# The tail of the S5 mixer: when the gated unit's fourth weight tile is loaded, where VectorE's first low part stands, and what TensorE turns in its wait

## The edit

SyncE's queue waits, ahead of the fourth tile of the gated unit, until both halves of the output products are done; the queue is in order, so the fifth tile also comes after that. TensorE no longer waits for all eight skip sums but for the first one, then makes 16 transposes of the identity into bank 0 (which nobody reads), and waits for the sixth sum. VectorE's first low part moves from behind the eighth skip sum to behind the sixth.

```diff
         def send_s5(sp, L):
             for i in range(8):
+                if i == NSLOT:
+                    sp.wait_ge(sem("s5_y_full"), 2)
                 send_plain(sp, (L, "glu", i), A["s5_w_glu"][0], (i % 2) * D + (i // 2) * TILE)
...
-            pe.wait_ge(sem("ys5_done"), 8)
+            pe.wait_ge(sem("ys5_done"), 1)
+            idle_turns(pe, 16, 0)
+            pe.wait_ge(sem("ys5_done"), 6)
             for i in range(8):
                 project(pe, (L, "glu", i), (x_high, x_low),
...
+            def rest_of_gelu(m):
+
+                pair = slice(2 * m, 2 * m + 2)
+                dve.wait_ge(sem("gelu_rounded"), m + 1)
+                dve.tensor_tensor(x_low[:, pair, :], y_s5[:, pair, :], x_high[:, pair, :].bitcast(F32),
+                                  ALU.subtract).then_inc(sem("gelu_split"), 1)
+
             for c in range(DC):
                 gh, q = divmod(c, 4)
                 dve.wait_ge(sem("yt_full"), gh + 1)
...
                     op0=ALU.mult, op1=ALU.add).then_inc(sem("ys5_done"), 1)
-            for m in range(4):
-                pair = slice(2 * m, 2 * m + 2)
-                dve.wait_ge(sem("gelu_rounded"), m + 1)
-                dve.tensor_tensor(x_low[:, pair, :], y_s5[:, pair, :], x_high[:, pair, :].bitcast(F32),
-                                  ALU.subtract).then_inc(sem("gelu_split"), 1)
+                if c == 5:
+                    rest_of_gelu(0)
+            for m in range(1, 4):
+                rest_of_gelu(m)
```

## What the kernel has to compute

```python
y = jnp.real(jnp.einsum('gcp,sbgp->sbgc', c, states)).reshape(seq, bsz, D_MODEL)
y = jnp.swapaxes(y, 0, 1) + d_skip.astype(f32) * h.astype(f32)
y = jax.nn.gelu(y).astype(h.dtype)
z = y @ w_glu + b_glu
z1, z2 = jnp.split(z, 2, axis=-1)
return z1 * jax.nn.sigmoid(z2)
```

## Baseline

| what | before |
|---|---|
| time, median of three | 1509.01 us |
| time of the profiled execution | 1512.72 us |
| its span | 1511.0 us |
| mean granted TensorE clock | 0.974 |
| TensorE busy | 1430.4 us (95%) |
| VectorE / ScalarE / GpSimd busy | 71% / 53% / 42% |
| chain that ended last: PE, DVE, ACT, issue | 76%, 17%, 3%, 2% |
| TensorE busy in 920 to 930 us, 930 to 940, 940 to 950, 950 to 960 | 10.00 us of 10.00 in each |
| instructions' own DMA queues | 99 packets of 1.62 MB and 33 of 0.27 MB in all |

### Its profile

The page is one execution under the profiler, slowest core; times in us unless marked ns, Lnnn a source line. Parts: engine busy times, 40 slices in busy tenths (PEclk is TensorE's granted clock), DMA queues, the critical chain, the costliest instruction groups (busy, mean ns, idle before and its releaser), DMA issues.

```text
span 1511.0 us, 33037 instructions
## 1 busy us (share of the span) xinstructions
PE 1430.4 (95%) x13742; PEld 1342.3 (89%) x13742; DVE 1067.8 (71%) x1596; ACT 804.5 (53%) x1326; POOL 634.6 (42%) x341
## 2 busy tenths in 40 slices
PE   7999999999999888999999678999999999999998
PEld 7888999989888777999988667999989988999988
DVE  6796798743485654798779984888755697697842
ACT  4557576543651333575653345576555457575642
POOL 5322365551004302386553642465554232355552
PEclk9999999999999997999999888999999999999999
DMA  5542455553434001366544013555565443355553
GB/s 167 168 140 95 156 170 194 168 199 108 137 114 140 4 3 58 114 196 198 185 160 155 2 44 92 166 176 191 166 197 158 140 140 112 118 190 173 189 175 105
DMA packets 212054, 210.10 MB, mean 139 GB/s; under 512 B 12098, under 2 KB 211058, under 8 KB 211922
## 3 DMA queue, kind: packets, MB, share of 16 engines
q1 hardware_dynamic: 210784, 206.65, 42.5%
q0 software_dynamic: 800, 1.46, 0.5%
q10 hardware_dynamic: 338, 0.10, 0.0%
HBM read 207.15 MB, written 1.05 MB: 138 GB/s over the span
## 4 chain that ended last, share of the span: by engine, by line
PE 76%; DVE 17%; ACT 3%; issue 2%; ACTq 0%; POOL 0%; DVEq 0%; POOLq 0%
PE psum L406 16%; PE psum L408 15%; PE psum L407 15%; PE psum L772 7%; PE psum L565 6%; PE psum L774 3%; DVE w_low L389 2%; DVE work L2504 2%; DVE work L2628 1%; DVE work L1266 1%; DVE x_low L517 1%; DVE work L1278 1%; PE psum L1636 1%; PE psum L1650 1%; ACT w_high L381 1%
## 5 line engine op out<-in xcount | busy, mean ns | idle before, releaser
L389 POOL TENSOR_TENSOR w_low<-ring,w_high 128x1024 fp32r<-128x1024 f32 (+1 forms) x185 | 458.0, 2476 | 714.9 <-ACT w_high L381 714.7
L406 PE MATMUL psum<-x_high,w_high 128*128 128x256 f32 x1856 | 533.5, 287 | 9.5 <-DVE w_low L389 5.9
L407 PE MATMUL psum<-x_low,w_high 128*128 128x256 f32 x1856 | 528.5, 285 | 0.0
L408 PE MATMUL psum<-x_high,w_low 128*128 128x256 f32 x1856 | 528.4, 285 | 0.0
L381 ACT ACTIVATE w_high<-ring 128x1024 fp32r<-128x1024 f32 (+1 forms) x368 | 377.1, 1037 | 214.6 <-PE psum L408 122.6
L389 DVE TENSOR_TENSOR w_low<-ring,w_high 128x1024 fp32r<-128x1024 f32 x183 | 302.6, 1654 | 155.0 <-ACT w_high L381 153.6
L406 PEld LDWEIGHTS psum<-x_high,w_high 128*128 128x128 f32 x1856 | 359.6, 194 | 14.7 <-issue 9.2
L407 PEld LDWEIGHTS psum<-x_low,w_high 128*128 128x128 f32 x1856 | 359.8, 194 | 1.1 <-issue 1.0
L408 PEld LDWEIGHTS psum<-x_high,w_low 128*128 128x128 f32 x1856 | 359.7, 194 | 0.0
L772 PE MATMUL psum<-inner,w_high 128*128 128x512 f32 x528 | 187.1, 399 | 1.5 <-DVE w_low L389 1.5
L883 DVE SCALAR_TENSOR_TENSOR work<-psum,par,work 128x255 f32<-128x255 f32 (+1 forms) x352 | 144.8, 472 | 46.0 <-ACT work L804 45.6
(11 more groups left out here) (327 smaller groups left out, 2185.1 us busy)
## 6 DMA issues: line engine op xcount, KB each, us to landing
ring<-in_ffn_w_up_dram SPq DMA_DIRECT2D x88, 1024.0 KB, 5.1
ring<-in_ffn_w_down_dram SPq DMA_DIRECT2D x32, 1024.0 KB, 5.0
ring<-in_dsa_w_in_dram SPq DMA_DIRECT2D x28, 1024.0 KB, 5.2
ring<-in_ffn_w_down_dram SPq DMA_DIRECT2D x16, 768.0 KB, 4.3
ring<-in_rwkv_w_rkv_dram SPq DMA_DIRECT2D x12, 1024.0 KB, 5.0
ring<-in_dsa_w_out_dram SPq DMA_DIRECT2D x8, 1024.0 KB, 5.0
ring<-in_s_w_glu_dram SPq DMA_DIRECT2D x8, 1024.0 KB, 5.5
ring<-in_rwkv_w_out_dram SPq DMA_DIRECT2D x4, 1024.0 KB, 4.9
```

Of the source, the lines that this page charges most:

```text
L389: eng.tensor_tensor(low, raw, high.bitcast(F32), ALU.subtract).then_inc(sem("w_split", b), 1)
L406: pe.matmul(out_, lhs[0], rhs[0], start=start, stop=False, skip_group_check=True)
L407: pe.matmul(out_, lhs[0], rhs[1], start=False, stop=False, skip_group_check=True)
L408: return pe.matmul(out_, lhs[1], rhs[0], start=False, stop=stop, skip_group_check=True)
```

## Measured

About level: a run takes 0.38% less time than it did.

| what | before | after |
|---|---|---|
| time, median of 8 runs each | 1508.66 us (1503.91 to 1512.5) | 1501.45 us (1499.79 to 1506.03) |
| ratio, 95% interval | | 0.9962 (0.9946 to 0.9978) |
| the profiled execution, its span | 1512.72, 1511.0 us | 1504.81, 1503.0 us |
| mean granted clock | 0.974 | 0.978 |

The change takes 7.2 us off the median; the interval puts the gain between 0.22% and 0.54%. Here is the timeline of the kernel after, 896 to 919 us, that answers to the earlier trace rows (start, length, engine, line, operation, idle time before it). L2456 and L2442 are the output products from the states and from the inputs, L2489 turns them, L489 is the identity, L2730 the skip sums, L2724 the low part, L406 the first matmul of the gated unit.

The account below looks back on a forecast made before the run. TensorE was taken as the path that sets the end; 5.0 us (issue gaps), 0.8 us (skip sums) and 1.5 us (clock) sum to 7.3 us, less what is given back, for 1502.2 us, range 1499.5 to 1506.5 us.

Parts of the forecast that it names:

- The forecast's sum of 7.3 us: On TensorE's path: 5.0 us from the gaps, 0.8 us from the skip sums, 1.5 us from the clock, before anything given back.
- The long stall is code behind the loads and goes with them.: Output products: TensorE's next instructions wait behind 2 MB of weights; holding both loads until the products are done removes the gap.
- It is worth 4.03 us.: Second issue gap inside the output products: all 4.03 us go with the two loads held back.
- Most of the gap of 1.18 us ahead of it goes too, 5.0 us together.: First issue gap in the output products: probably most of 1.18 us goes as well, 5.0 us with the 4.03 us.
- Two skip sums less ahead of the first low part, 0.8 us.: Eight skip sums take 3.23 us; first low part behind the sixth starts TensorE two earlier, 2 x 0.40 = 0.8 us.
- The clock, 1.5 us of 1.9.: TensorE from 916.34 to 921 us: full clock would save about 1.9 us; 1.5 us expected with stall gone and turns.
- The loads may catch the next block instead.: Strongest opposing case: 5.2 us lost in the gated unit's first tile, 2 us low clock, turns 1 us; ends at 1512 us.
- the half microsecond that the forecast kept back for this: Deduction from 7.3 us: loads run under transposes and the gated unit's start; next code may come some tenths late.
- The tiles are in time and the gain carries.: Gated unit: fourth tile not split before the second is half used; TensorE full behind, so the gain reaches the end.

## Looking back

### Why the prediction was right, and where it was not

The forecast was 1502.2 us (1499.5 to 1506.5); the measured median is 1501.45 us against 1508.66 us, ratio 0.9962 (0.9946 to 0.9978). The forecast's sum of 7.3 us met 7.25 us in the traces, with two steps off in opposite directions: what was put down to code was 1.1 us too large, what was put down to the clock 0.95 us too small. That the total came out is in part luck. A second profile of the kernel before, with a shorter stall, lies 6.48 us above the change in the same stretch, and the interval of the medians allows 3.3 to 8.1 us. The stretch runs from the first output product to GpSimd's low part behind the gated unit's first tile; it took 29.24 us before and 21.99 us after.

The main cause of the gain is that TensorE no longer waits, in the middle of the output products, for its next block of code behind 2 MB of weights. With the wait of SyncE's queue ahead of the fourth tile as the only change, that gap was gone and the kernel took 1503.86 us against 1508.61 us (0.9975, 0.9956 to 0.9993). With VectorE's earlier low part and the turns, and both loads left where they were, the gap was back at 2.93 us and the kernel took 1506.0 us. With 1 MB instead of 2 MB under the products it was 0.74 us. With 16 more instructions ahead of the products it stood eight products earlier, as the end of a block of code would.

- *The long stall is code behind the loads and goes with them.* Right, and shown. The packet of code (16.4 KB, on a DMA queue that the profile names "instruction") ran 5.20, 4.21, 4.20 and 3.96 us after TensorE had entered the block before it when both loads were under the products, 2.03 us after with one load, and 1.10 us after with none.
- *It is worth 4.03 us.* That is what this one profile of before held; in three other executions with both loads under the products it was 2.65 to 2.96 us. As a term of the median it should have been about 3 us.
- *Most of the gap of 1.18 us ahead of it goes too, 5.0 us together.* Wrong: this is the step that failed. It stayed in every kernel, at 1.20 to 1.73 us, and was 1.37 us in the change itself, with nothing on the DMA engines. It is also the end of a block (it moved by eight products too), but what fits it is the pace: TensorE works through 128 of the small products from the states in 1.95 us (15.2 ns each), while the packets of code in the change's trace ran at about 899.25 and 902.75 us, 3.5 us apart. The next block, mostly products from the inputs of 30.4 ns each, lasts 3.83 us and ended without a gap when no load was under way. No run slowed the products from the states to test this. The load's issue at 900.51 us fell beside it by chance. The packet that ends it, at 899.45 us in the kernel before, had run before the loads were issued. The term "5.0 us" was 3.93 us in the two traces (13.36 us from the first product to the last one before, 9.43 after).
- *Two skip sums less ahead of the first low part, 0.8 us.* Right: 3.14 us became 2.36 us.
- *The clock, 1.5 us of 1.9.* Under-sized. From the gated unit's first matmul to GpSimd's low part behind its first tile it took 7.82 us instead of 9.89 us, 2.07 us less, and the transposes ahead of the skip sums, which the sum had left out, 0.38 us less. The clock was 1.00 throughout. In the kernel before it was at 0.50 from about 911 us, ahead of the wait of 3.38 us, so that wait was not what brought it down; it fell in the wake of the stall in the output products. The turns are needed for it: with the turns left out of the change it fell to 0.50 after a wait of 2.85 us and the stretch was 1.24 us longer (one execution each), and with the loads held and nothing else the first tile began at 0.50 after 3.64 us of idle TensorE. Even with the stall left in, the turns helped: they ran at 1.2 GHz themselves and the gated unit at 2.4 GHz.
- *The loads may catch the next block instead.* They did not. After the change they run from about 907 to 914 us, and the next packet of code runs at about 906.55 us, ahead of them; the one after it at 913.9 to 914.0 us, at the end of the burst, and no gap followed. The matmuls of the gated unit come 0.12 us apart, so that a block of code lasts eight times as long as with the small products (15.2 ns each). Nothing of the half microsecond that the forecast kept back for this was lost in the traces.
- *The tiles are in time and the gain carries.* Right: the change was ahead by 7.63 us at GpSimd's low part behind the gated unit's first tile, 7.62 us some 90 us later, 7.95 us at the end.

The two parts nearly add up: in the traces the held loads alone shorten the stretch by 3.95 us, the other part alone by 4.02 us of which 1.10 us is luck of the stall, together 6.87 us against 7.25 us measured. By the medians the two are worth 4.75 and 2.61 us, together 7.4 us against 7.2 us for the whole change.

Left open: why the same two loads led to a gap of 2.65 us in one execution and of 4.03 us in another. The packet did not simply come last, as weight packets ran on for 1.7 us after it in the kernel before. The Trainium skill (DMA: Bandwidth & Descriptors, Queues, rings and completion order) has each DMA engine take turns between queues at packet granularity; weight packets on both sides of the code's packet fit that in kind. Turns of one packet of the profile each would not fit the length: on one engine a weight packet takes some 0.05 us (32 in 0.1 us on 16 engines), and the code ran 2.9 to 4.1 us later than with the engines free. No run here shows what it waited for, or on which engine's ring.

### What to carry to other kernels

A gap put down to issue, with all engines idle and the DMA engines full, is a reason to look at the instruction queue: count the instructions between two such gaps, and find the packet that ends them. Where straight-line code runs through tiny matmuls, keep bulk loads that nobody needs yet out from under it, and let them go when the matmuls are large again. When a wait of about three microseconds remains ahead of matmuls on the path, turns of the identity that fit into it keep the clock, or take the low clock on themselves. Take the size of a gap from more than one execution before it goes into a sum.

### What the runs showed of the hardware

- TensorE resumed 2.5 to 2.7 us after the packet of code ran, at the end of the second gap of five executions (909.71 - 907.05, 906.21 - 903.65, 903.79 - 901.25, 902.52 - 899.95, 901.78 - 899.25), and 2.4 us after it at the end of the first gap (901.85 - 899.45 before, 901.65 - 899.25 after the change).
- With nothing in its way the packet ran 1.1 us after TensorE entered the block before (in three executions). With the 2.6 us behind it that is about 3.7 us, and the block there lasted 3.83 us: no gap. At the first gap of the changed kernel TensorE entered the block at about 898.34 us (an estimate: 114 products of 15.2 ns behind 896.61 us), the packet ran at 899.25 us and TensorE resumed at 901.65 us: 3.3 us for a block that lasts 1.95 us, and a stall of 1.37 us on idle DMA engines. In the eight executions this stall was 1.2 to 1.7 us.
- The 16 turns took 1.97 us at 2.4 GHz and 3.39 us mostly at 1.2 GHz. The clock fell after idle waits of 3.64 and 2.85 us and also in the wake of the code stall; with a wait of 0.80 us behind the turns it did not.
